# Order of the second expert block's gate/up and the first block's down product, with separate counts for the two kinds of chunk

### What does this kernel compute?

```python
def expert_block(args):
    e, idx = args
    xb = tok_pad[idx]
    g = jnp.minimum(xb @ w_gate[e] + b_gate[e], SWIGLU_LIMIT)
    u = jnp.clip(xb @ w_up[e] + b_up[e], -SWIGLU_LIMIT, SWIGLU_LIMIT)
    a = (u + 1.0) * (g * jax.nn.sigmoid(SWIGLU_ALPHA * g))
    return a @ w_down[e] + b_down[e]
...
y = y.reshape(P, D) * slot_w[:, None].astype(y.dtype)
out = jax.ops.segment_sum(y, slot_tok, num_segments=T + 1)[:T]
```

### Which lines change?

The second block (block 1) is taken out of the loop's rotation. Its gather and gate/up follow block 0's gate/up directly; block 0's transposes, the opening of the sums (`open_sums`) and its down product come behind them, and the loop begins at pass 1. `used` is replaced by `ug` (four counts a block, gate/up) and `ud` (two counts a block, down); the tables hold blocks in place of chunks. SyncE loads chunks 3 to 5 of expert 1 ahead of its wait for the opened sums. VectorE and ScalarE get the matching code for block 0 ahead of their loops, and VectorE some waits in its loop.

```diff
                 load_first(1, c)
+
+
+            sp.wait_ge(s["tabr"], 4)
+            before = sp.value_load(table[0:1, TE:TE + 1], min_val=0, max_val=NB)
+            for c in range(3, CHUNKS):
+                sp.wait_ge(s["ug"], before * 4 + (c - 2))
+                sp.wait_ge(d_w[c], 16)
+                load_first(1, c)
             sp.wait_ge(s["opened"], 4)
             sp.dma_start(bple, a["b_ple_gate"][0:1, :].to_broadcast([P, D])).then_inc(d_tail, 16)
             sp.dma_start(gple, a["g_ple"][0:1, :].to_broadcast([P, D])).then_inc(d_gains, 16)
-
-
-            sp.wait_ge(s["tabr"], 4)
-            before = sp.value_load(table[0:1, TE:TE + 1], min_val=0, max_val=CHUNKS * NB)
-            for c in range(3, CHUNKS):
-                sp.wait_ge(s["used"], before + (c - 2))
-                sp.wait_ge(d_w[c], 16)
-                load_first(1, c)
             with sp.Fori(0, NE - AHEAD_OF_ROUTE) as ex:
...
+                    earlier = sp.value_load(table[0:1, bass.ds(ex + (TF + 2), 1)], min_val=0, max_val=NB)
                     for t in range(3):
                         with sp.If(turn_ == t):
                             for c, (w, half_) in enumerate(CH):
-                                sp.wait_ge(s["used"], earlier + (c + 4) if c < 3 else before + (c - 2))
+                                if c == 0:
+                                    sp.wait_ge(s["ug"], earlier * 4 + 4)
+                                elif c < 3:
+                                    sp.wait_ge(s["ud"], earlier * 2 + c)
+                                else:
+                                    sp.wait_ge(s["ug"], before * 4 + (c - 2))
                                 sp.wait_ge(d_w[c], landed)
...
+            sc.wait_ge(s["g"], 1)
+            sc.activation(sg, g, ACT.Sigmoid, scale=ALPHA).then_inc(s["sg"], 1)
+            sc.wait_ge(s["gx"], 2)
+            sc.copy(xg, ps[6][:]).then_inc(s["gxs"], 1)
+            sc.wait_ge(s["sT"], 1)
+            sc.copy(selT, ps[7][:, 0:S]).then_inc(s["sTs"], 1)
+            sc.wait_ge(s["aTt"], 1)
+            sc.copy(actT, ps[6][:]).then_inc(s["aTe"], 1)
+            sc.wait_ge(s["ud"], 2)
+            sc.copy(y, ps[7][:]).then_inc(s["ye"], 1)
             sc.wait_ge(s["tabr"], 2)
-            blocks = sc.value_load(table[0:1, TE + NE - 1:TE + NE], min_val=0, max_val=CHUNKS * NB)
-            with sc.Fori(0, NB, LAP) as lap:
-                with sc.If(lap * CHUNKS <= blocks):
+            blocks = sc.value_load(table[0:1, TE + NE - 1:TE + NE], min_val=0, max_val=NB)
+            with sc.Fori(1, NB, LAP) as lap:
+                with sc.If(lap <= blocks):
                     with sc.Fori(lap, lap + LAP) as b:
-                        with sc.If(b * CHUNKS <= blocks):
+                        with sc.If(b <= blocks):
...
-                            sc.wait_ge(s["used"], b * CHUNKS + CHUNKS)
-                            sc.copy(y, ps[7][:]).then_inc(s["ye"], CHUNKS)
+                            sc.wait_ge(s["ud"], b * 2 + 2)
+                            sc.copy(y, ps[7][:]).then_inc(s["ye"], 1)
...
-                m.then_inc(s["used"], 1)
+                m.then_inc(s["ug"], 1)
...
-                m.then_inc(s["used"], 1)
+                m.then_inc(s["ud"], 1)
...
                 gate_up(c, wslot[slot_of(0, c)])
                 for step in between:
                     step()
+            pe.wait_ge(s["sel"], 2)
+            gather()
+            pe.wait_ge(s["tabr"], 2)
+            turn_ = pe.value_load(table[0:1, TR + 1:TR + 2], min_val=0, max_val=2)
+            pe.wait_ge(s["gxs"], 2)
+            pe.wait_ge(s["onehot"], 2)
+            pe.wait_ge(s["g"], 1)
+            pe.wait_ge(s["uc"], 1)
+            open_biases()
+            for t in (1, 0):
+                with pe.If(turn_ == t):
+                    for c in range(4):
+                        pe.wait_ge(d_w[c], 16 * t + 16)
+                        gate_up(c, wslot[slot_of(t, c)])
+
+            pe.wait_ge(s["sel"], 2)
+            for i in range(TI):
+                m = pe.transpose(ps[7][:, P * i:P * i + P], selw[:, i], ident)
+            m.then_inc(s["sT"], 1)
+            pe.wait_ge(s["a"], 1)
+            for j in range(4):
+                m = pe.transpose(ps[6][:, P * j:P * j + P], act[:, j:512:4], ident)
+            m.then_inc(s["aTt"], 1)
             pe.wait_ge(s["tabr"], 4)
             for n in range(4):
                 open_sums(n)
-            blocks = pe.value_load(table[0:1, TE + NE - 1:TE + NE], min_val=0, max_val=CHUNKS * NB)
-            with pe.Fori(0, NB, LAP) as lap:
-                with pe.If(lap * CHUNKS <= blocks):
+            pe.wait_ge(s["sTs"], 1)
+            pe.wait_ge(s["aTe"], 1)
+            for c in range(4, CHUNKS):
+                pe.wait_ge(d_w[c], 16)
+                down(c, wslot[slot_of(0, c)])
+            blocks = pe.value_load(table[0:1, TE + NE - 1:TE + NE], min_val=0, max_val=NB)
+            with pe.Fori(1, NB, LAP) as lap:
+                with pe.If(lap <= blocks):
                     with pe.Fori(lap, lap + LAP) as b:
-                        with pe.If(b * CHUNKS <= blocks):
+                        with pe.If(b <= blocks):
 
                             loaded = pe.value_load(table[0:1, bass.ds(b + TB, 1)], min_val=0, max_val=16 * NX)
                             turn_ = pe.value_load(table[0:1, bass.ds(b + TR, 1)], min_val=0, max_val=2)
                             narrow = pe.value_load(table[0:1, bass.ds(b + TN, 1)], min_val=0, max_val=1)
-                            with pe.If(b >= 1):
-                                pe.wait_ge(s["ye"], b * CHUNKS)
-                                scatter()
+                            pe.wait_ge(s["ye"], b)
+                            scatter()
 
                             pe.wait_ge(s["sel"], b + 2)
...
+            dve.wait_ge(s["gx"], 1)
+            for i in range(TI):
+                dve.tensor_scalar(selw[:, i], mat("slot2"), posb[:, i, 0:1], wb[:, i, 0:1], ALU.is_equal, ALU.mult)
+            for i in range(TI):
+                m = dve.tensor_scalar(sel[:, i], mat("slot2")[:, 0:SLOTS], posb[:, i, 1:2], None, ALU.is_equal)
+            m.then_inc(s["sel"], 1)
+            dve.wait_ge(s["ug"], 4)
+            dve.tensor_scalar(onehot, mat("ones")[0:PARTS * NE, 0:SLOTS], oh3[:, 1:2], None, ALU.mult
+                              ).then_inc(s["onehot"], 1)
+            dve.tensor_scalar(g, ps[4][:], LIMIT, None, ALU.min).then_inc(s["g"], 1)
+            dve.tensor_scalar(u, ps[5][:], LIMIT, -LIMIT, ALU.min, ALU.max).then_inc(s["uc"], 1)
+            dve.wait_ge(s["uc"], 1)
+            dve.scalar_tensor_tensor(u, u, 1.0, g, ALU.add, ALU.mult).then_inc(s["uc"], 1)
+            dve.wait_ge(s["uc"], 2)
+            dve.wait_ge(s["sg"], 1)
+            dve.tensor_tensor(act, u, sg, ALU.mult).then_inc(s["a"], 1)
+
             dve.wait_ge(s["tabr"], 2)
-            blocks = dve.value_load(table[0:1, TE + NE - 1:TE + NE], min_val=0, max_val=CHUNKS * NB)
-            with dve.Fori(0, NB, LAP) as lap:
-                with dve.If(lap * CHUNKS <= blocks):
+            blocks = dve.value_load(table[0:1, TE + NE - 1:TE + NE], min_val=0, max_val=NB)
+            with dve.Fori(1, NB, LAP) as lap:
+                with dve.If(lap <= blocks):
                     with dve.Fori(lap, lap + LAP) as b:
-                        with dve.If(b * CHUNKS <= blocks):
+                        with dve.If(b <= blocks):
 
                             narrow = dve.value_load(table[0:1, bass.ds(b + TN, 1)], min_val=0, max_val=1)
                             with dve.If(narrow <= 0):
                                 dve.wait_ge(s["gx"], b + 1)
+                                dve.wait_ge(s["sT"], b)
                                 for i in range(TI):
                                     dve.tensor_scalar(selw[:, i], mat("slot2"), posb[:, i, bass.ds(b, 1)],
                                                       wb[:, i, bass.ds(b, 1)], ALU.is_equal, ALU.mult)
                                 next_select(b)
-                                dve.wait_ge(s["used"], b * CHUNKS + 4)
+                                dve.wait_ge(s["ug"], b * 4 + 4)
+                                dve.wait_ge(s["a"], b)
                                 dve.tensor_scalar(g, ps[4][:], LIMIT, None, ALU.min).then_inc(s["g"], 1)
                                 dve.tensor_scalar(u, ps[5][:], LIMIT, -LIMIT, ALU.min, ALU.max).then_inc(s["uc"], 1)
                                 dve.wait_ge(s["uc"], b * 2 + 1)
...
+                                dve.wait_ge(s["aTt"], b)
                                 dve.tensor_tensor(act, u, sg, ALU.mult).then_inc(s["a"], 1)
...
```

More of the change, by code:

```diff
@@ L247, in build @@
                  "pos pr prep proj projs pv pwT pwTs qr rawk rawq rest rotk rotq row rsa rsh sT sTs sc scat "
-                 "sel sg sna snh sqa sqh ssq start std tT tTs tab tabr tabv tok u uT uc ui ur used uts "
-                 "vv wr xT xn ye yi z rank split Y1 one").split()
```

(36 more changed lines are left out.)

### What does the profiler show before the change?

The page is one execution under the profiler, slowest core; times in us unless marked ns, Lnnn a source line. Parts: engine busy times, 40 slices in busy tenths (PEclk is TensorE's granted clock), DMA queues, the critical chain, the costliest instruction groups (busy, mean ns, idle before and its releaser), DMA issues.

```text
span 1159.7 us, 19326 instructions
## 1 busy us (share of the span) xinstructions
PE 956.0 (82%) x6682; PEld 425.2 (37%) x6683; DVE 248.8 (21%) x574; ACT 256.5 (22%) x393; POOL 30.7 (3%) x18
## 2 busy tenths in 40 slices
PE   6999999898987789899876666786666668999686
PEld 5667645333333233343332222232222223433232
DVE  2432765112121111211121111110101102111124
ACT  3113313113123111221221111121111111222114
POOL 0060102000000000000000000000000000000000
PEclk9999999999999899999998787898878879999899
DMA  9952235199999999999999999999999999999950
GB/s 329 379 224 74 96 145 218 46 407 429 429 390 428 428 429 428 429 429 374 426 427 431 427 429 429 427 430 427 429 430 427 430 427 428 431 427 428 429 220 37
DMA packets 40603, 420.65 MB, mean 363 GB/s; under 512 B 4935, under 2 KB 6248, under 8 KB 16776
## 3 DMA queue, kind: packets, MB, share of 16 engines
q1 hardware_dynamic: 40584, 420.38, 86.8%
HBM read 419.31 MB, written 1.05 MB: 362 GB/s over the span
## 4 chain that ended last, share of the span: by engine, by line
DMA 48%; PE 46%; issue 3%; DVE 2%; ACT 1%; SPq 0%; DVEq 0%; ACTq 0%
DMA ring<-in_w_up 46%; PE bank L970 8%; PE bank L986 6%; PE bank L655 6%; PE bank L1006 5%; PE bank L952 3%; PE bank L942 3%; PE bank L997 2%; PE bank L1122 2%; PE bank L822 2%; PE bank L645 1%; DMA ring<-in_w_down 1%; PE bank L704 1%; PE bank L794 1%; PE bank L1044 0%
## 5 line engine op out<-in xcount | busy, mean ns | idle before, releaser
L986 PE MATMUL bank<-ring,work 128*32 128x512 f32 x1600 | 231.8, 737 | 110.2 <-DMA ring<-in_w_up 108.7
L970 PE MATMUL bank<-ring,work 128*64 128x512 f32 x704 | 156.1, 595 | 12.5 <-DMA ring<-in_w_up 5.5
L986 PEld LDWEIGHTS bank<-ring,work 128*32 128x32 f32 x1600 | 65.4, 132 | 260.2 <-issue 259.5
L1475 DVE TENSOR_SCALAR work<-bank 64x512 f32<-64x512 f32 x25 | 17.1, 682 | 458.0 <-PE bank L986 458.0
L997 PE MATMUL bank<-ring,work 128*32 128x512 f32 x800 | 91.0, 595 | 3.4 <-issue 3.0
L952 PE MATMUL bank<-work 64*128 64x512 f32 x288 | 72.9, 624 | 23.4 <-issue 23.3
L970 PEld LDWEIGHTS bank<-ring,work 128*64 128x64 f32 x704 | 50.0, 137 | 110.3 <-issue 90.1
L584 ACT ACTIVATE work<-work 64x512 f32<-64x512 f32 x25 | 15.8, 630 | 335.7 <-DVE work L1476 335.7
L1006 PE MATMUL bank<-ring,work 128*64 128x512 f32 x352 | 78.0, 595 | 7.8 <-issue 6.9
L942 PE MATMUL bank<-small,work 128*128 128x64 bf16 x1776 | 73.0, 200 | 0.8 <-DVE small L1368 0.8
L655 PE MATMUL bank<-ring 128*128 128x256 f32 x320 | 72.0, 384 | 0.0
(11 more groups left out here) (269 smaller groups left out, 695.7 us busy)
## 6 DMA issues: line engine op xcount, KB each, us to landing
ring<-in_w_gate SPq DMA_DIRECT2D x62, 2048.0 KB, 28.8
ring<-in_w_up SPq DMA_DIRECT2D x62, 2048.0 KB, 29.2
ring<-in_w_down SPq DMA_DIRECT2D x62, 2048.0 KB, 29.2
ring<-in_w_in SPq DMA_DIRECT2D x6, 2048.0 KB, 15.0
ring<-in_w_out SPq DMA_DIRECT2D x1, 4096.0 KB, 17.2
ring<-in_w_ple_gate SPq DMA_DIRECT2D x2, 2048.0 KB, 30.7
h<-in_x SPq DMA_DIRECT2D x2, 512.0 KB, 4.3
ring<-in_dft SPq DMA_DIRECT2D x4, 256.0 KB, 10.3
```

The source lines that it names most:

```text
L970: m = pe.matmul(ps[bk][64 * hh:64 * hh + 64, :], xg[:, SLOTS * k:SLOTS * k + SLOTS], w[:, j, 512 * hh:512 * hh + 512], start=False, stop=k ...
L986: m = pe.matmul(ps[4][NARROW * q:NARROW * q + NARROW, :], xg[:, SLOTS * k:SLOTS * k + NARROW], (wg, wu)[q // 2][:, j, 512 * (q % 2):512 * ...
```

### What were the times without the change?

| what | value |
|---|---|
| median of 3 runs | 1162.3 us (1161.04 to 1163.08) |
| profiled execution | 1161.61 us, span 1159.7 us |
| granted TensorE clock, mean | 0.936 |
| PE (matmul) busy | 956.0 us, 82% |
| DVE, ACT busy | 248.8 us, 256.5 us |
| DMA moved | 420.65 MB, mean 363 GB/s |
| chain that ended last | DMA 48%, PE 46%, issue 3% |

### What did the forecast say?

TensorE was taken to bound the kernel up to about 322 us. About 1 us saved against copies of 0.8 and 0.9 us and a transpose wait of about 1 us gave +1.7 us: 1164 us, range 1160 to 1168.

### What happened to the run time?

Run time went up by 0.94%.

The changed kernel takes 1172.5 us (median of 4 runs, 1170.67 to 1174.73) against 1161.75 us (median of 4): a ratio of 1.0094, 95% interval 1.0082 to 1.0105. It is slower by 10.8 us, outside the forecast range. The traced run of the changed kernel is the slowest of its four, so the traces differ by more, 13.0 us in the span. All times here are of fast runs; one run of experiment 4, at 1190.85 us, was slow and is left out.

A forecast was written before the change was run, and what follows sets the result against it.

The forecast's parts named there:

- the time is set by TensorE's chain up to about 322 us: From routing to about 322 us TensorE's matmuls bound the kernel; issuing a weight chunk some 14 us earlier gains no time.
- the work between is unchanged: Between the loads issued at 230.80 and 250.69 us: gate/up stays 13.95 us, each down product 7.09 us; only gaps count.
- part of the 2.76 us without work ahead of the second gate/up, 1 us, is saved: TensorE's gap ahead of the second gate/up: an estimated 1 us saved, the straight code having one branch fewer.
- the bare copy of xg adds 0.8 us and that of y 0.9 us: xg copy between gather and gate/up adds about 0.8 us; y copy between block 0's down and scatter about 0.9 us.
- ScalarE enters its loop late and loads a table, so that the transposes wait 1 us: ScalarE enters its loop after y's copy, loads a table (1.28 us), takes a sigmoid; its transposes wait about 1 us.
- The rival that the gap vanishes and the path shortens by 3 us: 2.76 us gap vanishes, loop bookkeeping shrinks, early activation is free: 3 us shorter, 1159 us; chance 0.17 for over 0.2% faster.

The follow-up runs named there:

- experiment 4: Changed kernel with the wide and narrow gate/up branches of TensorE's loop exchanged in the program, execution order the same: 1174.80 us, ratio 1.0103 to the kernel before.
- experiments 4 and 5: experiment 4, then the same exchange of wide and narrow branches made alone in the kernel before the change: 1172.97 us, ratio 1.0102.

### Why was the prediction wrong?

The main cause: six fetches of instructions, of about 16 KB each, come in or just ahead of the first pass of TensorE's loop, and in that pass the engine stands still in gaps whose place follows the order of the code (experiments 4 and 5). That it waits there for code to which a branch goes and which has not yet been fetched is inferred from this. Before, the first pass was block 0's, which ends in a wide gate/up of 13.95 us, the last code of the loop's body; the last fetches came beside that work, and gaps of 0.90 and 2.76 us were seen, of which the first stands without a fetch too: 0.93 us at the same place in a later pass (at 310.14 us). With block 0 taken out, the first pass ends in a narrow gate/up (6.87 us) and then branches over the wide code: a gap of 8.99 us, and one of 3.14 us ahead of the down product. Of the 13.0 us between the traced spans, the gaps make about 6 us; about 6.7 us is work that ran slower where the granted clock was 0.50, 4.2 us of it behind those two gaps. With the narrow and the wide branch merely exchanged in the changed program, 1.13 us was left of the 8.99 us and 10.5 us of gaps came before the narrow gate/up, while the time stayed, 1174.80 us; the same exchange in the old order, where no product, wait or load changed, took 1172.97 us, 1.0102 of the kernel before and as slow as the change itself.

The queue in the traces fits this: 0.23 MB in 14 fetches before, with fetches in the gap of 2.76 us and in those of 3.14 and 8.99 us after. From 300 to 1100 us the loop ran without a fetch over code that had needed six, so the whole body stayed. With about 512 instructions more in the body, never executed, it no longer did: 361 fetches, and the kernel took 2009.99 us. How much code stays was not measured beyond these two sizes.

Point by point:

- That the time is set by TensorE's chain up to about 322 us, and not by when a transfer starts: right. The load of expert 1's chunk 3 was issued 15.9 us earlier, the stream then stood at 0 GB/s from 249 to 254 us, and the lateness of TensorE went through to the end (13.2 us at the load issued at 321.99 us before, 13.0 us in the span). Putting the old load order back gave 1174.65 us.
- That the work between is unchanged, so that the sum is of gaps: right for the products, wrong for their speed. Block 0's down product took 9.60 us, not 7.09, at a granted clock of 0.50 from 230 to 235 us, straight behind the opening of the sums, whose products use 32 rows; up to there TensorE had been busy without a gap since 211.38 us. Before, the slow stretch (0.50 from 212 to 215 us), also behind the opening of the sums, fell on the gather and transposes. That those 32-row products bring the clock down was not isolated. The second down product, 8.78 us, and the second scatter, 3.78 us, were slow behind their gaps. What brings the clock down behind the gaps was not isolated either: the trace has 0.50 from 271 to 278 us and 1.00 from 258 to 265 us.
- That part of the 2.76 us without work ahead of the second gate/up, 1 us, is saved, since the straight code has one branch fewer: this step failed. The gap was taken for the price of a branch; that 1 us was the author's estimate, and no run shows it. At the same place, between the opening with biases (L962) and the products (L970) of a wide gate/up, a later pass has 0.15 us without work (at 291.08 us). The gap belonged to the loop's first pass, and that pass wasn't removed but moved to block 1. The term of -1 us should have been about +6 us: 0.90 and 2.76 us of gaps went, 3.14 and 8.99 us came where 0.98 and 1.34 us had been. The other part of the loss is the clock's, below.
- That the bare copy of xg adds 0.8 us and that of y 0.9 us: about right, 0.65 us each with signals (0.59 us the copy).
- That ScalarE enters its loop late and loads a table, so that the transposes wait 1 us: wrong and small. They waited 0.29 us, against 0.34 us before, and the table loads had left the loop (ACT busy 165.5 against 256.5 us), off the path.
- The rival that the gap vanishes and the path shortens by 3 us shared the misreading. Up to the first scatter the kernel did gain 0.39 us: against the 3.66 us of gaps saved there stood 2.51 us of slower down product and 1.3 us of copies, with smaller items on both sides.

That traffic queued ahead of the fetches made the gap was the first theory after the result. It fell: with the next loads held back until the gap was over, the queues were idle from about 267 us on but for fetches, and the gap was 8.29 us, the time 1174.96 us. Traffic does add to such gaps elsewhere: with 6 MB of needless loads under the first pass of the old order the gaps went from 3.66 (0.90 and 2.76) to 9.64 us and the time to 1170.92 us.

Open: the fetches' start times are seen, not when they were asked for, so the 8.99 us is not split exactly among them. The order of the code decides where the gap stands (behind the narrow gate/up or ahead of it); what fills all of it is not seen. In the changed kernel the two fetches in the gap (started at 266.4 and 266.7 us) had landed by 268.9 us, the next one started only at 273.7 us, together with the scatter (273.76 us), and no packet of a fetch moved in the 4.9 us between. With the code exchanged in the old order, 4.8 us lie between the fetch's landing (236.9 us) and the scatter (241.72 us) too; with the loads held back it is 5.1 us, and there a third fetch ran from 270.6 to 271.9 us. The gap of 2.76 us before has 1.95 us from landing to work. What holds TensorE in those 5 us stays open. The clock's part, about 6.7 us in the slow down products and the second scatter with what follows it (2.51, 1.69 and 2.5 us), was read from the trace and not isolated.

### What carries over to other kernels?

Idle time called "issue" at the first pass through a loop can come with the loading of the loop's code (here gaps of 3.14 and 8.99 us, with fetches in both): look for the instruction queue in the same stretch, and ask which branch goes over code not yet used. When a block is taken out ahead of a loop, the pass that pays moves with it (here from block 0 to block 1), so let the first pass end in long work at the end of the body. Writing last what the first pass executes was worth 11 us in the old order, where that is the wide gate/up of 13.95 us, and nothing in the changed kernel, where it is the narrow one of 6.87 us and the gaps only moved ahead of it. Keep a check on the size of a loop's body, unused branches included: here about 512 instructions that never ran cost 848 us.

### What did the runs show of the hardware?

- About 512 instructions that are never executed, in a loop whose body had needed six fetches, took the kernel from 1161.91 to 2009.99 us; fetches rose from 14 to 361, and the loop's head waited 770.1 us in 36 times.
- On idle queues consecutive fetches of one first pass started 3.0 to 3.6 us apart (221.1, 224.1, 227.3 and 230.9 us before, the last as weights began to flow), and two started together with the loads held back (265.9 and 266.1 us). In the first pass 0.98 us of idle time ahead of a down product became 3.14 us; with 415 GB/s of weights under it, 6.04 us.
- Exchanging the places of two branches in the program, with no change in what is executed, moved the time of the kernel before by 1% (1161.91 to 1172.97 us).
